# Two weight units done in pairs of pieces, and 30, 30 and 26 pieces in the first three steps, in a hybrid encoder layer on eight cores

## The chip, the cores and the metric

The kernel runs on the 8 cores of one Trainium2 chip. Every core runs the same program on its own share of the queries; the projection stage that this change touches is computed by every core in full. The metric is device time in microseconds (us) of the slowest core, as the median of several runs.

## The reference

One post-norm layer over 2048 tokens of width 1024. What matters here is its first part:

```python
h = x @ w_in                                   # one combined input projection
q, k, v, z, b, a, c_q, c_kv, k_r = jnp.split(h, IN_SPLITS, axis=-1)
qkv = jax.nn.silu(causal_dwconv(jnp.concatenate([q, k, v], -1), conv_w))
...
o_gdn = gated_delta_rule(q, k, v, g, beta)     # scan over chunks of 64 tokens
o_mla = mla_attention(q_nope, q_rope, k_nope, k_rope, v_m)
mix = jnp.concatenate([o_gdn, o_mla], axis=-1) @ w_out
```

In the gated delta rule each chunk needs the solution of a unit lower triangular system, and then a state is carried from chunk to chunk. A SwiGLU network, two layer norms and a gated embedding follow.

## The kernel before

Four stages run one after the other: `prefix` (projection and delta rule, to about 560 us), `latents`, `attention` and `tail`. Only `prefix` is touched.

**Pieces.** The projection works on 4 token blocks of 512 tokens. A unit is one slab of 128 output features for one block: 11 units a block, and 11 more for the last block, 55 in all, numbered 0 to 54. A unit has 8 pieces, one for each 128 rows of the contraction; piece 11.4 is the fifth of unit 11. A piece is three matmuls of 512 columns (lines 699 to 701), since x and the weights are each split into a high and a low part: ScalarE makes the high part (`pre_x_hi` line 1013, `pre_w_hi` line 1022), VectorE the low part (`pre_x_lo` line 1334, `pre_w_lo` line 1338). Units take turns in two PSUM banks, so unit n starts only when ScalarE has emptied the bank of unit n-2 (`leave`, lines 1037 to 1049; `h_free`). Eight x chunks of a block are held split, but only four raw (`pre_x_raw`): SyncE loads chunk j+4 when chunk j has been split (line 441), and a chunk of the next block may be split only when the last unit of this block has used the old one (`x_used`).

**Steps.** Step -1 does the 88 pieces of the first block. Steps 0 to 18 then run a software pipeline over the 16 tiles of 128 tokens: step r starts tile r (transposes, grams, matrix L), lets GpSimd do the forward substitution of tile r-1 (lines 415 to 425), solves tile r-2 on TensorE and advances the state by tile r-3. Each step has 12 points, (r, 0) to (r, 11), and `projection_plan` hands pieces to the points. TensorE, ScalarE, VectorE and SyncE each run their own list in a fixed order. What follows a piece (splitting x, splitting weights, emptying the bank, convolution, loads) is put one or two points behind that piece on its engine.

**The substitution's way.** VectorE makes L of tile m at the end of step m (line 1440). SyncE stores it (line 468), waits for the store and loads its diagonal blocks (line 478); GpSimd substitutes; SyncE stores and reloads the result (lines 482, 529); VectorE spreads it into U (line 1456) at the end of step m+1; TensorE uses it at the start of step m+2 (line 786), for tile 0 at point 3 of step 2, directly ahead of line 802.

Of the kernel before, what the change touches and what calls it, by code (L numbers as in the profile page):

```python
# [50 lines left out]
KD = D_MODEL // P  # L51
# [8 lines left out]
N_FULL = T_CKV + KC  # L60
# [48 lines left out]
GATES_AT = 9  # L109
LATE = TILES - PER_BLOCK  # L110
LATE_PIECES = (22, 22, 22, 22)


def projection_plan():

    units = [(b, m) for b in range(BLOCKS) for m in range(N_FULL)] + [(BLOCKS - 1, m) for m in range(N_FULL, N_IN)]  # L120
    pieces = [(u, k) for u in range(len(units)) for k in range(KD)]
    steps = [(-1, N_FULL * KD)]
    full = len(pieces) - N_FULL * KD - sum(LATE_PIECES)
    steps += [(r, full * (r + 1) // LATE - full * r // LATE) for r in range(LATE)]
    steps += [(LATE + i, count) for i, count in enumerate(LATE_PIECES)]
    end = TILES + 3
    plan = {(r, i): {"pieces": [], "act": [], "dve": []} for r in range(-1, end) for i in range(POINTS)}
    after = lambda at, n: divmod((at[0] * POINTS + at[1]) + n, POINTS)
    n = 0
    for r, count in steps:  # L130
        for i in range(POINTS):
            plan[r, i]["pieces"] = pieces[n + count * i // POINTS:n + count * (i + 1) // POINTS]
        n += count
    assert n == len(pieces)
    convs = []
    for r, i in sorted(plan):
        for u, k in plan[r, i]["pieces"]:
            b, m = units[u]
            one, two = plan[after((r, i), 1)], plan[after((r, i), 2)]
            if m == N_FULL - 1 and b + 1 < BLOCKS:  # L140
                one["act"].append(("x", b + 1, k))
                one["dve"].append(("x", b + 1, k))
            if k == KD - 1:
                one["act"].append(("leave", u, None))
                if u + 3 < len(units):
                    one["act"].append(("w", u + 3, None))
                    one["dve"].append(("w", u + 3, None))
                if u + 5 < len(units):
                    two["act"].append(("load", u + 5, None))
                if T_K <= m < T_CKV or T_Q <= m < T_CQ:  # L150
                    two["dve"].append(("conv", u, None))
                    convs.append((u, after((r, i), 2)))

    for u, at in convs:
        while at[0] >= 0 and at[1] not in SILU_AT[at[0] < LATE:]:
            at = after(at, 1)
        plan[at]["act"].append(("silu", u, None))
    return units, plan


def prefix(nc, a, hT, tables, blocks_L, blocks_U, mix, shared):
# [20 lines left out]
    PI_IN = 3.1415925  # L182
    PRE = 18
    units, plan = projection_plan()
    ALL = len(units)
    with ExitStack() as ctx:
# [2424 lines left out]
```

## Time and profile before

| | us |
|---|---|
| median of 3 runs | 999.27 (995.89 to 1013.22) |
| the profiled execution | 1000.31 |
| its span, slowest core (core 4) | 998.6 |
| the other cores | 984.1 to 994.5 |
| TensorE matmul busy, of the span | 893.5 (89%) |
| VectorE, ScalarE, GpSimd busy | 624.8, 471.3, 266.9 |

The prediction's sum is made against 1000.31. A row of the timeline gives the start, the duration, the engine, the source line, the operation with the tiles that it writes and reads, how many instructions were merged, and in brackets how long the engine had stood idle and who released it. PE is TensorE's matmul, DVE VectorE, ACT ScalarE, POOL GpSimd, SPq and ACTq the DMA issues of SyncE and ScalarE.

### The profile page before, as it was taken

To read this page: it belongs to the slowest core of one execution; us is meant where nothing else is said; L and a number is where in the kernel's file an instruction comes from. 1 tells how busy PE (TensorE), PEld (TensorE's weight loads), DVE (VectorE), ACT (ScalarE), POOL (GpSimd) and SP (SyncE) were. 2 spreads that over 40 slices of the span, in tenths; PEclk is the share of its full clock that TensorE was granted. 3 is DMA by queue.
4 is the path that set the end of the run, shared out by engine and by line. 5 is a ranking of instruction groups with operands and counts; after the bars stand their busy time and mean duration, and the time that the engine had idled before them with its cause. 6 is when DMAs were issued, how large, how long until landed. Compare 5 with 4: busy or idle time off the path is not lost. (4 is left out here: it accounts for less than half of the span.)

```text
span 998.6 us, 15337 instructions; the slowest of 8 cores (984.1 to 998.6 us)
## 1 busy us (share of the span) xinstructions
PE 893.5 (89%) x5442; PEld 775.3 (78%) x5442; DVE 624.8 (63%) x1256; ACT 471.3 (47%) x1053; POOL 266.9 (27%) x564
## 2 busy tenths in 40 slices
PE   5997989989999999988978577899878999999986
PEld 4775768868787878887968456788867999998875
DVE  4674658747876778777657863445448655554473
ACT  4455644735555545565444642333346444444431
POOL 4900464264655454556440400000000000000001
PEclk9997989999999999997998868999989999999999
DMA  7336312432134222424144070000045755656601
GB/s 211 106 106 188 109 57 74 144 92 76 52 83 122 76 58 60 99 78 120 28 132 96 14 219 0 1 1 1 1 156 204 245 186 188 216 189 191 188 0 43
DMA packets 52533, 105.11 MB, mean 105 GB/s; under 512 B 22249, under 2 KB 23017, under 8 KB 52073
## 3 DMA queue, kind: packets, MB, share of 16 engines
q1 hardware_dynamic: 44682, 75.82, 25.5%
q10 hardware_dynamic: 7776, 28.32, 9.5%
q8 instruction: 44, 0.72, 0.3%
q14 instruction: 31, 0.25, 0.1%
HBM read 93.10 MB, written 9.44 MB: 103 GB/s over the span
## 5 line engine op out<-in xcount | busy, mean ns | idle before, releaser
L699 PE MATMUL pre_h<-pre_x_hi,pre_w_lo 128*128 128x512 f32 (+1 forms) x440 | 187.4, 426 | 20.3 <-DVE pre_x_lo L1334 9.0
L700 PE MATMUL pre_h<-pre_x_lo,pre_w_hi 128*128 128x512 f32 (+1 forms) x440 | 168.2, 382 | 0.0
L701 PE MATMUL pre_h<-pre_x_hi,pre_w_hi 128*128 128x512 f32 (+1 forms) x440 | 167.6, 381 | 0.0
L2412 DVE TENSOR_TENSOR tail_w_lo<-early_w_raw,tail_w_hi 128x1024 fp32r<-128x1024 f32 x84 | 101.6, 1223 | 61.1 <-ACT tail_w_hi L2331 61.0
L699 PEld LDWEIGHTS pre_h<-pre_x_hi,pre_w_lo 128*128 128x128 f32 x440 | 86.0, 196 | 39.5 <-DVE pre_x_lo L1334 10.4
L2331 ACT ACTIVATE tail_w_hi<-early_w_raw 128x1024 fp32r<-128x1024 f32 x84 | 87.6, 1055 | 59.0 <-PE tail_low_ps L2273 29.5
L1338 DVE TENSOR_TENSOR pre_w_lo<-pre_w_raw,pre_w_hi 128x1024 fp32r<-128x1024 f32 x55 | 73.1, 1330 | 61.0 <-ACT pre_w_hi L1022 60.8
L2271 PE MATMUL tail_low_ps<-tail_xT_hi,tail_w_lo 128*128 128x256 f32 x352 | 100.6, 286 | 0.7 <-DVE tail_xT_lo L2465 0.7
L2272 PE MATMUL tail_low_ps<-tail_xT_lo,tail_w_hi 128*128 128x256 f32 x352 | 100.4, 285 | 0.0
L2273 PE MATMUL tail_low_ps<-tail_xT_hi,tail_w_hi 128*128 128x256 f32 x352 | 100.4, 285 | 0.0
L701 PEld LDWEIGHTS pre_h<-pre_x_hi,pre_w_hi 128*128 128x128 f32 x440 | 85.6, 195 | 16.9
L700 PEld LDWEIGHTS pre_h<-pre_x_lo,pre_w_hi 128*128 128x128 f32 x440 | 86.4, 196 | 15.4 <-issue 3.8
L1355 DVE SCALAR_TENSOR_TENSOR pre_conv<-pre_h_pad,pre_taps,pre_conv 128x512 f32<-128x512 f32 (+1 forms) x108 | 87.3, 808 | 3.8
L423 POOL TENSOR_TENSOR pre_part<-pre_blk,pre_inv 32x14 f32<-32x14 f32 (+6 forms) x224 | 82.1, 366 | 17.5
L425 POOL TENSOR_TENSOR pre_inv<-pre_inv,pre_part 32x14 f32<-32x14 f32 (+6 forms) x224 | 82.0, 366 | 17.5
L2218 POOL TENSOR_TENSOR tail_sig<-tail_sig,tail_y 128x512 f32<-128x512 f32 x2 | 3.3, 1678 | 255.4 <-DVE tail_sig L2523 255.4
L2271 PEld LDWEIGHTS tail_low_ps<-tail_xT_hi,tail_w_lo 128*128 128x128 f32 x352 | 68.5, 195 | 1.0 <-issue 1.0
L2272 PEld LDWEIGHTS tail_low_ps<-tail_xT_lo,tail_w_hi 128*128 128x128 f32 x352 | 68.5, 195 | 0.0
L2273 PEld LDWEIGHTS tail_low_ps<-tail_xT_hi,tail_w_hi 128*128 128x128 f32 x352 | 68.4, 194 | 0.0
L1022 ACT ACTIVATE pre_w_hi<-pre_w_raw 128x1024 fp32r<-128x1024 f32 x55 | 58.0, 1056 | 3.8 <-DMA pre_w_raw<-w_in 3.8
L415 POOL TENSOR_TENSOR pre_inv<-pre_ident_b,pre_blk 32x256 f32<-32x256 f32 x16 | 14.8, 926 | 149.3 <-DMA pre_blk<-scratch_blocks_L 149.3
L2006 ACT ACTIVATE at_prob<-at_score_ps,at_top 128x512 f32<-128x512 f32 (+1 forms) x32 | 21.1, 672 | 55.8 <-DVE at_top L2052 55.8
(368 smaller groups left out, 2012.5 us busy)
## 6 DMA issues: line engine op xcount, KB each, us to landing
early_w_raw<-w_tail SPq DMA_DIRECT2D x84, 512.0 KB, 3.7
pre_w_raw<-w_in ACTq DMA_DIRECT2D x50, 512.0 KB, 4.1
pre_x_raw<-xT SPq DMA_DIRECT2D x32, 256.0 KB, 5.2
scratch_blocks_L<-pre_L SPq DMA_DIRECT2D x12, 256.0 KB, 2.3
pre_w_raw<-w_in SPq DMA_DIRECT2D x5, 512.0 KB, 5.0
scratch_hT<-pre_lat_out SPq DMA_DIRECT2D x8, 256.0 KB, 5.0
lt_kv_raw<-scratch_hT SPq DMA_DIRECT2D x4, 512.0 KB, 6.0
tail_affine<-affine SPq DMA_DIRECT2D x2, 1024.0 KB, 8.8
```

What stands on the lines that cost most here:

```text
L423: eng.tensor_tensor(to, by, row, ALU.mult).then_inc(inv_step, 1)
L425: eng.tensor_tensor(rest, rest, to, ALU.subtract).then_inc(inv_step, 1)
L699: pe.matmul(acc, w_lo[:, slot, ws], x_hi[:, k, cols], start=(k == 0), stop=False)
L700: pe.matmul(acc, w_hi[:, slot, ws], x_lo[:, k, cols], start=False, stop=False)
L701: op = pe.matmul(acc, w_hi[:, slot, ws], x_hi[:, k, cols], start=False, stop=(k == KD - 1))
L1338: dve.tensor_tensor(w_lo[:, n % W_RING], w_raw[:, n % W_RAW], w_hi[:, n % W_RING].bitcast(F32), ALU.subtract).then_inc(w_lo_done, 1)
L1355: op = dve.scalar_tensor_tensor(to, src, tap, to, ALU.mult, ALU.add)
L2271: pe.matmul(to, w_lo[:, slot, ws], xT_hi[:, k], start=(k == 0), stop=False)
L2272: pe.matmul(to, w_hi[:, slot, ws], xT_lo[:, k], start=False, stop=False)
L2273: op = pe.matmul(to, w_hi[:, slot, ws], xT_hi[:, k], start=False, stop=(k == KD - 1))
L2331: act.activation(w_hi[:, u % RING], w_raw[:, u % RAW], ACT.Copy).then_inc(w_hi_done, 1)
L2412: dve.tensor_tensor(w_lo[:, u % RING], w_raw[:, u % RAW], w_hi[:, u % RING].bitcast(F32), ALU.subtract).then_inc(w_lo_done, 1)
```

## The change

The pieces of units 9 and 10, the last two of the first token block, alternate: 9.0, 10.0, 9.1, 10.1 and so on. And where the 264 pieces of steps 0 to 11 were dealt out evenly, 22 a step, steps 0, 1 and 2 now get 30, 30 and 26, and steps 3 to 11 share the other 178, 19 or 20 each. Steps 12 to 15 keep 22.

```diff
+FIRST_PIECES = (30, 30, 26)
...
     pieces = [(u, k) for u in range(len(units)) for k in range(KD)]
+    pair = KD * (N_FULL - 2)
+    pieces[pair:pair + 2 * KD] = [(N_FULL - 2 + j, k) for k in range(KD) for j in range(2)]
     steps = [(-1, N_FULL * KD)]
-    full = len(pieces) - N_FULL * KD - sum(LATE_PIECES)
-    steps += [(r, full * (r + 1) // LATE - full * r // LATE) for r in range(LATE)]
+    steps += list(enumerate(FIRST_PIECES))
+    full = len(pieces) - N_FULL * KD - sum(FIRST_PIECES) - sum(LATE_PIECES)
+    share = LATE - len(FIRST_PIECES)
+    steps += [(len(FIRST_PIECES) + r, full * (r + 1) // share - full * r // share) for r in range(share)]
```

No instruction is added or removed; all that hangs on a piece moves with it on every engine. Line numbers of the changed kernel are 5 higher. Three places follow.

ScalarE at the change of the first two blocks, before, from unit 8's `leave` (first row) on; line 1049 is the `leave` of unit 9, then of unit 10.

```order
L1039 ACTIVATE pre_h_pad<-pre_h 128x512
L1022 ACTIVATE pre_w_hi<-pre_w_raw 128x1024
L1064 ACTIVATE pre_vT<-pre_conv 128x512
L1180 ACTIVATE pre_vb<-pre_kdec 128x512
L1181 ACTIVATE pre_vb<-pre_kdec 128x512
L1183 ACTIVATE pre_vb<-pre_vb,pre_half_pi 128x512
L1017 DMA pre_w_raw<-w_in 128x1024
L1049 ACTIVATE pre_lat_out<-pre_h 128x512
L1022 ACTIVATE pre_w_hi<-pre_w_raw 128x1024
L1064 ACTIVATE pre_vT<-pre_conv 128x512
L1265 ACT_TABLE_LOAD
L1017 DMA pre_w_raw<-w_in 128x1024
```

The same place of the changed kernel, from the DMA issue on; line 1054 is the `leave`, line 1018 the split of x.

```order
L1022 DMA pre_w_raw<-w_in 128x1024
L1018 ACTIVATE pre_x_hi<-pre_x_raw 128x512 x4
L1069 ACTIVATE pre_vT<-pre_conv 128x512
L1270 ACT_TABLE_LOAD
L1018 ACTIVATE pre_x_hi<-pre_x_raw 128x512 x3
L1054 ACTIVATE pre_lat_out<-pre_h 128x512
L1027 ACTIVATE pre_w_hi<-pre_w_raw 128x1024
L1018 ACTIVATE pre_x_hi<-pre_x_raw 128x512
L1054 ACTIVATE pre_lat_out<-pre_h 128x512
```

Before, all eight splits of block 1 come behind the first list. Now seven of them stand ahead of unit 9's `leave`, for which unit 11 waits.

VectorE from the end of step 2 into step 3, before: L of tile 2 (line 1440), the spread of U of tile 1 (line 1456), then step 3 with the update of U of tile 1 (line 1488).

```order
L1440 SCALAR_TENSOR_TENSOR pre_L<-pre_b,pre_made,pre_dec 128x128 x4
L1490 TENSOR_SCALAR pre_U<-pre_solve 64x2x64 x2
L1456 TENSOR_TENSOR pre_U<-pre_u_blk,pre_diag 128x512
L1338 TENSOR_TENSOR pre_w_lo<-pre_w_raw,pre_w_hi 128x1024
L1501 SCALAR_TENSOR_TENSOR pre_rhs<-pre_step,pre_made,pre_vb 128x128 x4
L1468 STREAM_TRANSPOSE pre_T<-pre_U 128x256 x2
L1477 TENSOR_TENSOR pre_Z<-pre_solve,pre_corner 128x2x64 x2
L1352 TENSOR_SCALAR pre_conv<-pre_h_pad,pre_taps 128x512
L1355 SCALAR_TENSOR_TENSOR pre_conv<-pre_h_pad,pre_taps,pre_conv 128x512 x3
L1488 TENSOR_TENSOR pre_U<-pre_U,pre_solve 128x8x16 x2
```

The same place now.

```order
L1339 TENSOR_TENSOR pre_x_lo<-pre_x_raw,pre_x_hi 128x512
L1445 SCALAR_TENSOR_TENSOR pre_L<-pre_b,pre_made,pre_dec 128x128 x4
L1495 TENSOR_SCALAR pre_U<-pre_solve 64x2x64 x2
L1461 TENSOR_TENSOR pre_U<-pre_u_blk,pre_diag 128x512
L1339 TENSOR_TENSOR pre_x_lo<-pre_x_raw,pre_x_hi 128x512 x2
L1506 SCALAR_TENSOR_TENSOR pre_rhs<-pre_step,pre_made,pre_vb 128x128 x4
L1473 STREAM_TRANSPOSE pre_T<-pre_U 128x256 x2
L1482 TENSOR_TENSOR pre_Z<-pre_solve,pre_corner 128x2x64 x2
L1339 TENSOR_TENSOR pre_x_lo<-pre_x_raw,pre_x_hi 128x512 x5
L1343 TENSOR_TENSOR pre_w_lo<-pre_w_raw,pre_w_hi 128x1024
L1493 TENSOR_TENSOR pre_U<-pre_U,pre_solve 128x8x16 x2
```

The eight splits of block 2, which stood around the border of steps 3 and 4, stand around that of steps 2 and 3, the last five and a weight split ahead of the update of U.

SyncE around the same x loads, before: six x loads, the store of L of tile 3, its four block loads, two x loads.

```order
L455 DMA scratch_hT<-pre_lat_out 128x512
L441 DMA pre_x_raw<-xT 128x512 x6
L468 DMA scratch_blocks_L<-pre_L 128x512
L478 DMA pre_blk<-scratch_blocks_L 8x16x16 x4
L441 DMA pre_x_raw<-xT 128x512 x2
```

Now, with L of tile 2.

```order
L446 DMA pre_x_raw<-xT 128x512
L460 DMA scratch_hT<-pre_lat_out 128x512
L446 DMA pre_x_raw<-xT 128x512 x2
L473 DMA scratch_blocks_L<-pre_L 128x512
L483 DMA pre_blk<-scratch_blocks_L 8x16x16 x4
L446 DMA pre_x_raw<-xT 128x512 x5
```

The first four loads of such a group fetch chunks 4 to 7 of the block that is about to start. Before, all four stood ahead of the store of L; now the fourth stands behind the block loads.

## Rows read from the trace of the kernel before

**Rows 1.** Cores: microseconds from first to last instruction, mean granted TensorE clock.

```profile
core 4: 998.6 us, clock 0.949
```

**Rows 2.** Stretches of core 4: length, busy per engine (instructions), granted clock, DMA.

```profile
127.30:160.70 33.40, 28.39 (x150) 22.77 (x148) 23.26 (x55) 16.43 (x46) 19.11 (x44) 0.90 0.23 68
160.70:187.70 27.00, 26.84 (x167) 22.56 (x166) 21.02 (x53) 14.52 (x41) 12.98 (x31) 1.00 0.30 93
214.80:247.60 32.80, 28.39 (x164) 23.22 (x162) 22.12 (x56) 12.47 (x38) 16.02 (x33) 0.95 0.21 54
```

**Rows 3.** Timeline of TensorE, 69 to 98 us.

```profile
70.12 0.40 PE L699 MATMUL pre_h<-pre_x_hi,pre_w_lo 128*128 128x512 f32 x1
...
70.83 0.39 PE L699 MATMUL pre_h<-pre_x_hi,pre_w_lo 128*128 128x512 f32 x1
...
91.31 0.79 PE L699 MATMUL pre_h<-pre_x_hi,pre_w_lo 128*128 128x512 f32 x1 [6.80 <-DVE pre_x_lo L1334]
...
97.32 0.39 PE L699 MATMUL pre_h<-pre_x_hi,pre_w_lo 128*128 128x512 f32 x1
```

**Rows 4.** Timeline of ScalarE, 71 to 93 us.

```profile
71.97 0.59 ACT L1039 ACTIVATE pre_h_pad<-pre_h 128x512 f32<-128x512 f32 x1
...
76.47 0.58 ACT L1049 ACTIVATE pre_lat_out<-pre_h 128x512 f32<-128x512 f32 x1
...
89.90 2.63 ACT L1013 ACTIVATE pre_x_hi<-pre_x_raw 128x512 fp32r<-128x512 f32 x4 [7.73 <-DMA pre_x_raw<-xT]
```

**Rows 5.** Timeline of VectorE, 69 to 95 us.

```profile
75.66 2.33 DVE L1355 SCALAR_TENSOR_TENSOR pre_conv<-pre_h_pad,pre_taps,pre_conv 128x512 f32<-128x512 f32 x3
...
80.64 2.50 DVE L1334 TENSOR_TENSOR pre_x_lo<-pre_x_raw,pre_x_hi 128x512 fp32r<-128x512 f32 x4 [1.38 <-ACT pre_x_hi L1013]
```

**Rows 6.** Issue to landing of the eight x loads at 81 to 93 us.

```profile
DMA to landing us min/median/max: 2.9/7.1/8.7
```

**Rows 7.** DMA issues: count, KB each, median us to landing, at 183 and at 197 us.

```profile
pre_x_raw<-xT SPq DMA_DIRECT2D x2, 256.0 KB, 3.3
...
pre_x_raw<-xT SPq DMA_DIRECT2D x2, 256.0 KB, 4.9
```

**Rows 8.** Timeline of TensorE: the gram of tile 0, and the first solve.

```profile
105.62 1.05 PE L767 MATMUL pre_b<-pre_kT 128*128 128x128 f32 x8
...
135.07 1.10 PE L786 MATMUL pre_solve<-pre_U,pre_L 128*128 128x64 f32 x8 [2.24 <-DVE pre_U L1456]
138.69 1.97 PE L802 MATMUL pre_solve<-pre_Z,pre_T 128*128 128x64 f32 x8 [2.51 <-DVE pre_Z L1477]
```

**Rows 9.** Timeline of SyncE, 180 to 203 us.

```profile
190.22 0.45 SPq L468 DMA_DIRECT2D scratch_blocks_L<-pre_L  x1
195.15 1.74 SPq L478 DMA_DIRECT2D pre_blk<-scratch_blocks_L  x4
196.93 0.83 SPq L441 DMA_DIRECT2D pre_x_raw<-xT  x2
```

**Rows 10.** The same for a step without x loads.

```profile
158.98 0.34 SPq L468 DMA_DIRECT2D scratch_blocks_L<-pre_L  x1
161.31 1.38 SPq L478 DMA_DIRECT2D pre_blk<-scratch_blocks_L  x4
```

**Rows 11.** Weight split on ScalarE and VectorE, update of U, second solve on TensorE.

```profile
192.97 1.05 ACT L1022 ACTIVATE pre_w_hi<-pre_w_raw 128x1024 fp32r<-128x1024 f32 x1
...
194.04 1.23 DVE L1338 TENSOR_TENSOR pre_w_lo<-pre_w_raw,pre_w_hi 128x1024 fp32r<-128x1024 f32 x1 [0.66 <-ACT pre_w_hi L1022]
...
168.48 0.29 DVE L1488 TENSOR_TENSOR pre_U<-pre_U,pre_solve 128x128 f32<-128x128 f32 x1 [2.56 <-PE pre_solve L802]
...
172.47 1.00 PE L786 MATMUL pre_solve<-pre_U,pre_L 128*128 128x64 f32 x8
```

**Rows 12.** Timeline of TensorE, 214 to 226 us.

```profile
219.58 1.58 PE L786 MATMUL pre_solve<-pre_U,pre_L 128*128 128x64 f32 x8 [3.83 <-DVE pre_U L1456]
```

**Rows 13.** Who waited for whom, 0 to 560 us: total, times, longest.

```profile
PE pre_step L821 <- DVE pre_rhs L1501: 2.1, 4, 1.0
```

## The prediction

> **What bounds the kernel.** I read the spans of the cores first: the slowest, core 4, is 998.6 us long [rows 1], so 1.7 us of the profiled 1000.31 lie around it. 1000.31 is 1.04 above the median of 999.27, and the sum is made against it. TensorE's matmuls are busy for 89% of that span, so only what it doesn't do in the prefix can be gained: waits, and time at the half clock. Next the stretches of the first steps, cut where a step's first transposes stand. Step 3 (from 160.70) has hardly a gap in 27.00 us and a granted clock of 1.00; step 2 (from 127.30) takes 33.40 at 0.90, step 5 (from 214.80) 32.80 at 0.95 [rows 2]. Then the timeline of TensorE at the places where it stands: 6.80 us at 91.31 for a split of x [rows 3], 2.24 and 2.51 us in the first solve of tile 0 [rows 8], 3.83 us in step 5 for the U of tile 3 [rows 12]. The reader should see in these rows that each long wait is for something that began at a time of its own (a load, a substitution), and that pieces are the only filler. A piece takes 0.70 us (70.83 less 70.12, [rows 3]).
>
> The number of pieces is the same before and after. What the first steps have more, steps 3 to 11 have less, so the work cancels and only five waits and their clock count.
>
> **A, the end of the first block.** Before, the split of x1.0 starts on VectorE at 80.64 [rows 5], since x may be split only when the block's last unit has used it; the load into its raw buffer follows, takes between 2.9 and 8.7 us [rows 6], and TensorE stands until 91.31. Now 9.k and 10.k use chunk k together, so the splits start when unit 8's convolution ends, at 75.66 + 2.33 = 78.0 [rows 5], and at 2.50 / 4 = 0.63 each the loads of x1.4 to x1.6 are issued at 78.7, 79.3 and 79.9. Against that stand two new waits. Piece 10.0 needs unit 8's bank, free at 71.97 + 0.59 = 72.6 [rows 4], where TensorE is there at 70.8: the 15 pieces from there end at 72.6 + 10.5 = 83.1. Unit 11 needs unit 9's bank, and ScalarE empties it only behind the split of x1.6 (the order above). For the landing I take 5.0 us, below the median of 7.1 since the four loads now run without the other four among them. Then x1.6 is there at 84.9, its split (2.63 / 4 = 0.66) and the `leave` (0.58) [rows 4] end at 86.2, and TensorE waits 3.1 us. Unit 11 then takes 8 x 0.70 = 5.6, some 0.5 (an estimate) for splits that come just behind, and a loss to the clock. Before, the four pieces from 91.31 to 97.32 [rows 3] took 6.0 instead of 2.8, so 3.2 went to the half clock after a stand of 6.80; after 3.1 I take half of it, 1.7. Unit 12 starts at 94.0 instead of 97.32: **-3.3**. With a landing of 2.9 and no loss of clock it would start at 90.2 (-7.1); with 8.7 and the whole 3.2 at 99.2 (+1.9).
>
> **B, step 2's first solve.** 16 pieces more lie in steps 0 and 1 and one more ahead of the solve: 17 x 0.70 = 11.9 us of cover. Without the stand TensorE came there at 135.07 - 2.24 = 132.8 [rows 8]; now at 132.8 + 11.9 - 3.3 = 141.4. The gram from which L of tile 0 comes is at 105.62, and 29.4 us later U is there [rows 8]; seven of the added pieces stand ahead of the gram, so U comes at 105.6 + 4.9 - 3.3 + 29.4 = 136.6, 4.8 us early. The 2.24 goes. Of the 2.51 behind it a part stays, as VectorE's Z still lies between the two solves; I estimate 1.0. The clock of 0.90 over 33.40 us [rows 2] is a loss of 3.3, and these two stands precede it; I give back 3.1. Together 2.24 + 1.51 + 3.1: **-6.8**. All of it would be -8.0; with the clock unmoved -3.7.
>
> **C, step 3, a wait that the change makes.** VectorE's update of tile 1's U now stands behind the last five splits of block 2 and a weight split, and the second solve on TensorE waits for that U; behind the solve are queued the rest of the step's pieces and its state. The last of these splits, x2.7, hangs on a load that SyncE now issues behind the store of L of tile 2 and its four block loads, and SyncE holds there until the store has landed. Rows of steps with and without x loads price it. The store was issued 190.22 - 187.70 = 2.5 us into its step; the block loads came 4.93 later, and the next x load 1.78 after them [rows 2, 9]: 9.2 us into the step. It lands in 4.9 [rows 7]; then come the split on ScalarE (0.66), unit 21's `leave` (0.58) [rows 4], the weight split's high part (1.05), its low part (1.23) and the update of U (0.29) [rows 11], 3.8 together. U is ready 17.9 us into the step. TensorE came to the second solve at 172.47 - 160.70 = 11.8 [rows 2, 11], and with two pieces less at 10.4. It waits 7.5. Stands of this kind are followed by a loss of clock of (1 - 0.95) x 32.80 = 1.6 in step 5 and of 3.3 in step 2 [rows 2]; I take 2.0, near step 5's, which also has one long stand. **+9.5**. Bound below: the store and the block loads as when SyncE has no x loads, 2.33 + 1.38 [rows 10], the landing 3.3 [rows 7]: U at 13.3, wait 2.9, no loss of clock, +2.9. Bound above: a landing of 8.7 [rows 6]: wait 11.3, clock 3.3, +14.6.
>
> The row shows 4.9 us for a load of 256 KB beside the step's other traffic and 3.3 for one with less [rows 7]. The Trainium skill, "DMA: Bandwidth & Descriptors", section "Anatomy of one DMA — SWDGE (gpsimd) path", fits transfers that GpSimd issues by 2.0 us plus the bytes over 436 thousand per us; an estimate from it for 256 KB is 2.6 us, by which C would be about +2.9 and the sum about 990. These loads are SyncE's and were seen at neither so short a time, and the row decides.
>
> **D, step 5.** Before, the store and the block loads of tile 3's L stood behind six x loads on SyncE, and TensorE waited 3.83 for its U [rows 12]. Now the x loads lie a step earlier. The wait goes, and the 1.6 of clock behind it: **-5.4**. The slowest core sets the time; the others are shorter by at least 4.1 us (998.6 less 994.5 in the table), so should this wait be core 4's alone, the gain could be as low as 0 for the next core.
>
> **E, steps 3 to 11.** They have 178 / 9 = 19.8 pieces instead of 22, 2.2 x 0.70 = 1.5 us less cover in each, 13.9 in all. Where a step is set by VectorE's and GpSimd's chain and not by TensorE, its length stays and this is lost. The prefix now has few such waits: state products waited for VectorE 4 times, 2.1 us in all [rows 13]. I take it that one such wait will stand in each of the nine steps, 9 x 2.1 / 4 = 4.7, less the 2.1: **+2.6**. Bounds 0 and, if every step keeps its length, 13.9.
>
> Sum: -3.3 - 6.8 + 9.5 - 5.4 + 2.6 = -3.4, so 1000.3 - 3.4 = **996.9 us**.
>
> **Rivals.** First, *transfers land as quickly as in quiet steps*. For it speaks that the group of x loads is now cut in two by the block loads; against it that the step still moves everything [rows 2]. C is 2.9 and the time 990.3; with A at its best too, 986.5. Second, the other side: *x2.7 lands late*, as in the first block [rows 6]. The wait at step 3's second solve is 11.3, C is 14.6 and the time 1002.0. It decides from the point where C exceeds 12.9, that is a wait above 9.6 with 3.3 of clock, or a landing above 7.0 us. The median of 7.1 in the first block speaks for it, the medians at the later border (3.3 and 4.9) against it [rows 6, 7]. Third, *the chain bounds steps 3 to 11*: E is 13.9, the time 1008.2. Step 3's matmuls are busy 26.84 of 27.00 us and VectorE only 22.56 [rows 2], which speaks against it. Fourth, *the moved pieces don't do what they are there for*: step 2's clock stays low (B -3.7) and the wait in step 5 is found again (D 0), as tile 3's U has its own traffic. The time is 1005.2. Against it speaks that 11.9 us of cover stand against 4.75 of waits [rows 8].
>
> **How the numbers follow.** The forecast has a chance of 0.45, the first rival 0.22, the second 0.17, the third and the fourth 0.08 each. The time named is the forecast's, 996.9, whose own range is 992 to 1001. The range for 8 in 10 runs from 986 (the first rival with A's best) to 1007 (up to nearly the third). A measurement of this kernel tells about 2% from no change, 20 us: faster than that needs all of A, B and D at their best, 7.1 + 8.0 + 5.4 = 20.5, with nothing paid in step 3, 0.03; slower needs +20, the third rival and the second with little gained, 0.03; within 0.94.
>
> **What will show it.** In the changed profile: a wait of about 1.8 us at piece 10.0 and one of about 3 at unit 11's start, no 6.8 one. No wait at step 2's first solve and a clock near 1.00 there. A wait of about 7 at step 3's second solve, on VectorE's U, with the half clock after it; if it is below 3 the first rival holds, above 9.6 the second. No 3.8 in step 5. Steps 3 to 11 about 25.4 us long; if they are still 27, the third rival holds. Wrong it would be most of all if another chain, which now runs under cover, becomes late in steps 0 to 2.

## The result, and the profile of the changed kernel

The changed kernel took 1009.88 us (median of 4 runs, 1007.13 to 1013.43) against 1006.25 for the kernel before in its runs beside them; the ratio is **1.0109, 95% interval 1.0063 to 1.0156**: about 1% slower, and outside the stated range of 986 to 1007. (In some executions of any kernel on this chip two or more cores run at a lower granted clock for a stretch, in the profiled ones always behind `prefix`, and as the ratios leave out only part of these executions, a column below gives beside each ratio the mean span of the *undisturbed cores*, those with a mean granted clock of 0.935 or more.) By these spans the changed kernel is 8.7 us longer, 1000.5 against 991.8. The profiled execution took 1007.13 us, with core 1 the slowest, where core 4 was it before [rows 1].

Cores of the changed kernel, as in [rows 1]:

```profile
core 1: 1005.4 us, clock 0.951
...
core 4: 993.6 us, clock 0.957
```

Where the time went is best seen in the times at which TensorE reaches a step, called places here, as means over the eight cores of the two profiled executions (worked out from each core's timeline; the last column is the gain or loss of the stretch after the pieces that it has more or less, at 0.70 us each, are taken off):

| start of | before | changed | stretch ending there, pieces apart |
|---|---|---|---|
| unit 12 | 96.0 | 92.9 | -3.1 (term A) |
| step 3 | 159.2 | 167.4 | 8.2 - 20 x 0.70 + 3.1 = -2.7 (B) |
| step 4 | 186.1 | 199.6 | 5.3 + 3 x 0.70 = +7.4 (C) |
| step 6 | 244.9 | 250.4 | -8.0 + 4 x 0.70 = -5.2 (D) |
| step 12 | 409.9 | 413.0 | -2.4 + 13 x 0.70 = +6.7 (E) |
| step 14 | 459.6 | 464.9 | +2.2, the same pieces (not forecast) |
| latents | 566.1 (latest core 570.0) | 571.6 (580.5) | |

The stretches of core 1 in the changed kernel, with the columns of [rows 2]: steps 2, 3, 4, 5, 7 and 13.

```profile
135.69:169.89 34.20, 30.96 (x161) 24.89 (x160) 24.29 (x57) 16.43 (x46) 17.46 (x33) 0.90 0.25 65
169.89:201.94 32.05, 27.82 (x158) 23.04 (x157) 17.01 (x50) 16.49 (x43) 12.96 (x31) 0.89 0.48 153
201.94:226.98 25.04, 25.04 (x157) 20.84 (x156) 20.32 (x48) 12.25 (x36) 15.23 (x31) 1.00 0.25 69
226.98:252.77 25.79, 25.34 (x158) 20.77 (x156) 18.63 (x52) 15.18 (x40) 15.54 (x31) 1.00 0.22 65
278.97:307.43 28.46, 25.03 (x158) 20.81 (x157) 19.51 (x57) 15.72 (x41) 15.54 (x31) 1.00 0.38 114
...
434.56:470.48 35.92, 26.87 (x168) 25.06 (x165) 22.12 (x61) 16.90 (x40) 17.41 (x46) 0.76 0.27 79
```

Step 2 is as long, and its clock as low, as before [rows 2], though its first solve waits no more. Step 3, full before (26.84 of 27.00 us), has lost 5 us and its clock. Steps 4 and 5 are clean. Step 13 of this core takes 35.92 us; the longest of any core before was 29.6.

**The end of the first block** (timelines of TensorE and ScalarE, core 1; compare [rows 3, 4]):

```profile
71.91 0.47 PE L704 MATMUL pre_h<-pre_x_hi,pre_w_lo 128*128 128x512 f32 x1 [1.72 <-ACT pre_h_pad L1044]
...
85.59 0.77 PE L704 MATMUL pre_h<-pre_x_hi,pre_w_lo 128*128 128x512 f32 x1 [2.94 <-issue]
```

```profile
84.37 0.63 ACT L1018 ACTIVATE pre_x_hi<-pre_x_raw 128x512 fp32r<-128x512 f32 x1 [2.31 <-DMA pre_x_raw<-xT]
84.91 0.58 ACT L1054 ACTIVATE pre_lat_out<-pre_h 128x512 f32<-128x512 f32 x1
```

The 6.8 us stand is gone; 1.72 stand at piece 10.0 and 2.94 at 11.0, the latter until the `leave` of unit 9 that ScalarE does behind the split of x1.6.

**Step 2** (timelines of TensorE and VectorE, core 1; compare [rows 8]):

```profile
141.72 1.00 PE L791 MATMUL pre_solve<-pre_U,pre_L 128*128 128x64 f32 x8
142.66 1.10 PE L807 MATMUL pre_solve<-pre_Z,pre_T 128*128 128x64 f32 x8
...
150.56 1.97 PE L791 MATMUL pre_solve<-pre_U,pre_L 128*128 128x64 f32 x8 [3.24 <-DVE pre_U L1493]
```

```profile
143.48 2.33 DVE L1360 SCALAR_TENSOR_TENSOR pre_conv<-pre_h_pad,pre_taps,pre_conv 128x512 f32<-128x512 f32 x3
145.73 1.22 DVE L1343 TENSOR_TENSOR pre_w_lo<-pre_w_raw,pre_w_hi 128x1024 fp32r<-128x1024 f32 x1
146.86 1.08 DVE L1357 TENSOR_SCALAR pre_conv<-pre_h_pad,pre_taps 128x512 f32<-128x512 f32 x1
147.98 2.33 DVE L1360 SCALAR_TENSOR_TENSOR pre_conv<-pre_h_pad,pre_taps,pre_conv 128x512 f32<-128x512 f32 x3
150.22 0.48 DVE L1493 TENSOR_TENSOR pre_U<-pre_U,pre_solve 128x128 f32<-128x128 f32 x2
```

The first solve runs at 141.72 without a wait, and the Z behind it too. Then VectorE does two convolutions and a weight split before the update of U for which the second solve waits, 3.24 us. The y of the solve was there at 142.66 + 1.10 = 143.8, the update came 6.4 us later.

**Step 3** (timelines of SyncE, VectorE and TensorE, core 1):

```profile
171.72 0.43 SPq L473 DMA_DIRECT2D scratch_blocks_L<-pre_L  x1
175.79 1.76 SPq L483 DMA_DIRECT2D pre_blk<-scratch_blocks_L  x4
177.59 5.21 SPq L446 DMA_DIRECT2D pre_x_raw<-xT  x5
```

```profile
181.76 0.69 DVE L1339 TENSOR_TENSOR pre_x_lo<-pre_x_raw,pre_x_hi 128x512 fp32r<-128x512 f32 x1 [5.26 <-ACT pre_x_hi L1018]
183.19 1.23 DVE L1343 TENSOR_TENSOR pre_w_lo<-pre_w_raw,pre_w_hi 128x1024 fp32r<-128x1024 f32 x1 [0.74 <-ACT pre_w_hi L1027]
184.33 0.48 DVE L1493 TENSOR_TENSOR pre_U<-pre_U,pre_solve 128x128 f32<-128x128 f32 x2
```

```profile
184.66 1.97 PE L791 MATMUL pre_solve<-pre_U,pre_L 128*128 128x64 f32 x8 [4.24 <-DVE pre_U L1493]
```

This is the forecast wait link by link: store, block loads, x2.7's load, its split (VectorE stands 5.26 us for it), unit 24's split, U, and TensorE after 4.24 us.

**Step 7** (timelines of VectorE and TensorE, core 1): the same at the next block's end, at the third solve, with the last splits of block 3 and unit 35's weight split ahead of the second update of U.

```profile
298.01 1.34 DVE L1339 TENSOR_TENSOR pre_x_lo<-pre_x_raw,pre_x_hi 128x512 fp32r<-128x512 f32 x2
299.28 1.28 DVE L1343 TENSOR_TENSOR pre_w_lo<-pre_w_raw,pre_w_hi 128x1024 fp32r<-128x1024 f32 x1
300.48 0.47 DVE L1493 TENSOR_TENSOR pre_U<-pre_U,pre_solve 128x128 f32<-128x128 f32 x2
```

```profile
300.81 0.30 PE L795 MATMUL pre_solve<-lt_ident,pre_U 64*64 64x64 f32 x2 [2.31 <-DVE pre_U L1493]
```

**Steps 11 to 13** (timelines of SyncE and ScalarE, core 1, then core 4, where TensorE has no long wait at the start of step 13; and TensorE there on core 1). ACTq is ScalarE's weight load, line 487 the store of the substitution's result, line 534 its reload:

```profile
407.20 0.33 ACTq L1022 DMA_DIRECT2D pre_w_raw<-w_in  x1
...
408.53 0.32 SPq L487 DMA_DIRECT2D scratch_blocks_U<-pre_inv  x1
...
411.24 0.39 SPq L534 DMA_DIRECT2D pre_u_blk<-scratch_blocks_U  x1
...
412.21 0.43 SPq L473 DMA_DIRECT2D scratch_blocks_L<-pre_L  x1
417.06 1.75 SPq L483 DMA_DIRECT2D pre_blk<-scratch_blocks_L  x4
```

```profile
405.21 0.32 SPq L487 DMA_DIRECT2D scratch_blocks_U<-pre_inv  x1
406.30 0.33 ACTq L1022 DMA_DIRECT2D pre_w_raw<-w_in  x1
406.69 0.39 SPq L534 DMA_DIRECT2D pre_u_blk<-scratch_blocks_U  x1
...
409.83 0.33 SPq L473 DMA_DIRECT2D scratch_blocks_L<-pre_L  x1
412.06 1.38 SPq L483 DMA_DIRECT2D pre_blk<-scratch_blocks_L  x4
```

```profile
440.12 1.97 PE L791 MATMUL pre_solve<-pre_U,pre_L 128*128 128x64 f32 x8 [4.96 <-DVE pre_U L1461]
```

On core 1 tile 10's substitution ends so late in step 11 that its reload and a latent store go out just ahead of the store of tile 11's L. That store takes 417.06 - 412.21 = 4.85 us to land, where on core 4 it takes 412.06 - 409.83 = 2.23. Tile 11's U is then late for step 13, TensorE stands 4.96 us, and the step's clock falls to 0.76 (0.88 on this core before).

The rows show one thing more. On core 1 ScalarE's weight load went out 1.33 us ahead of the store of tile 10's result, which took 411.24 - 408.53 = 2.71 us; on core 4 it went out 1.09 behind it, and the store took 1.48. So it is on all eight cores: 2.7 to 3.6 us on the five with the weight load ahead, 1.5 on the three with it behind. In the five kernels below with 20 pieces in steps 9 to 11, the 19 cores with a step 13 of 33 us or more are all among the 28 with the weight load ahead; on the other 12 it takes 29.6 at most. No run moved the weight load alone, so that it is the cause is not shown.

### The profile page after: what moved, and what is told of

The parts are those of the page before. It is cut to its first block and busy times, and to the rows that moved or that the text cites. A ratio compares the mean times of both kernels' runs of the same rounds, so it can differ in the third digit from the quotient of the medians.

```text
span 1005.4 us, 15333 instructions; the slowest of 8 cores (989.8 to 1005.4 us)
## 1 busy us (share of the span) xinstructions
PE 894.9 (89%) x5442; PEld 776.9 (77%) x5442; DVE 620.4 (62%) x1256; ACT 466.1 (46%) x1049; POOL 276.8 (28%) x564
## 5 line engine op out<-in xcount | busy, mean ns | idle before, releaser
L2336 ACT ACTIVATE tail_w_hi<-early_w_raw 128x1024 fp32r<-128x1024 f32 x84 | 87.3, 1055 | 57.2 <-PE tail_low_ps L2278 29.7
L428 POOL TENSOR_TENSOR pre_part<-pre_blk,pre_inv 32x14 f32<-32x14 f32 (+6 forms) x224 | 88.0, 393 | 17.6
L1360 DVE SCALAR_TENSOR_TENSOR pre_conv<-pre_h_pad,pre_taps,pre_conv 128x512 f32<-128x512 f32 (+1 forms) x108 | 83.1, 769 | 3.8
L420 POOL TENSOR_TENSOR pre_inv<-pre_ident_b,pre_blk 32x256 f32<-32x256 f32 x16 | 17.4, 1088 | 158.2 <-DMA pre_blk<-scratch_blocks_L 158.2
```

The source lines that it names most:

```text
L428: eng.tensor_tensor(to, by, row, ALU.mult).then_inc(inv_step, 1)
L1360: op = dve.scalar_tensor_tensor(to, src, tap, to, ALU.mult, ALU.add)
L2336: act.activation(w_hi[:, u % RING], w_raw[:, u % RAW], ACT.Copy).then_inc(w_hi_done, 1)
```

## The experiments

All times below are means over the eight cores of each kernel's profiled execution, at the same places as above; the ratios are of the kernel's time to that of the kernel before on the same chip, with the 95% interval. The last column is the mean span of the undisturbed cores over all executions; its difference from the kernel before is known to 1 or 1.5 us, for the changed kernel to 2 (estimates by resampling the executions). The places come from one execution each: five kernels whose work is the same up to unit 12 (changed, early_u, border, ahead, late_cover) reach it at 90.4 to 92.9, so a difference of 2 us between two of these kernels shows little by itself.

| kernel | unit 12 | step 4 | step 12 | step 14 | ratio | undisturbed cores |
|---|---|---|---|---|---|---|
| before | 96.0 | 186.1 | 409.9 | 459.6 | 1 | 991.8 |
| changed | 92.9 | 199.6 | 413.0 | 464.9 | 1.0109 (1.0063 to 1.0156) | 1000.5 |
| pair_only | 92.3 | 183.4 | 406.9 | 457.3 | 1.0015 (0.9947 to 1.0083) | 990.3 |
| first_only | 96.1 | 203.0 | 416.9 | 469.6 | 1.0139 (1.0039 to 1.0239) | 1003.7 |
| early_u | 91.6 | 190.4 | 406.5 | 459.0 | 0.9983 (0.9935 to 1.0032) | 993.7 |
| border | 90.4 | 193.2 | 406.9 | 457.0 | 0.9956 (0.9872 to 1.0041) | 992.0 |
| leave_first | 88.9 | 196.3 | 410.4 | 464.8 | 0.9993 (0.9939 to 1.0046) | 997.5 |
| ahead | 91.2 | 189.9 | 403.7 | 456.5 | 0.9951 (0.9895 to 1.0006) | 992.3 |
| pair_ahead | 92.4 | 184.6 | 409.3 | 459.4 | no interval | 991.2 |
| kept_border | 92.1 | 183.0 | 407.4 | 457.2 | 0.9894 (0.9776 to 1.0013) | 989.3 |
| kept_leave | 88.7 | 182.1 | 407.0 | 456.8 | 0.9890 (0.9823 to 0.9957) | 988.6 |
| even_leave | 89.0 | 182.0 | 405.4 | 455.3 | 0.9842 (0.9781 to 0.9902) | 988.2 |
| late_cover | 91.9 | 198.0 | 410.2 | 460.5 | 0.9954 (0.9886 to 1.0023) | 992.6 |
| all_three | 89.1 | 188.6 | 404.8 | 455.7 | 0.9968 (0.9899 to 1.0037) | 988.4 |

### The two parts apart: pair_only and first_only

```diff
-FIRST_PIECES = (30, 30, 26)
+FIRST_PIECES = (22, 22, 22)      pair_only
...
-    pair = KD * (N_FULL - 2)      first_only
-    pieces[pair:pair + 2 * KD] = [(N_FULL - 2 + j, k) for k in range(KD) for j in range(2)]
```

> Units 9 and 10 in pairs, but 22 pieces in each of steps 0 to 11 as before. The pair alone brought unit 12's start from a mean of 96.0 us to 92.9 in the two profiles. If that gain is the pair's and nothing gives it back, unit 12 starts at about 93 (with 22 pieces in step 0 too) and the kernel takes 3 us less than before, ratio 0.997, with the later steps as before (steps 4 and 5 about 29 us, step 7 about 27). Rival: step 2's solve waits for a substitution that starts no earlier, and eats the gain: step 2 grows by 3 us and the time is that of before.

> Only the 30, 30 and 26 pieces, the first block's pieces in the old order. If the two parts add, this is the changed kernel plus 3 us: ratio about 1.014, the waits of 3.2 us in step 2, 4.2 to 5.3 in step 3 and 2.5 in step 7 as in the changed kernel. Rival: the 30, 30, 26 need the earlier x of the pair, so that the loss is larger than the sum (over 1.02); or the pair itself is the loss, so that this is as fast as before.

With the pairs alone unit 12 starts 3.7 us earlier, step 12 3.0 and step 14 2.3: the gain of A is the pairs', and most of it lasts. With the numbers alone unit 12 starts where it did, and step 14 is 10.0 us late. -2.3 and +10.0 make +7.7, where the changed kernel has +5.3. **The loss is that of 30, 30 and 26.** The ratio does not tell pair_only from the kernel before; by the undisturbed cores it is 1.4 us shorter, and first_only 11.9 longer.

### The waits of steps 2 and 3: early_u

```diff
+                if r in (2, 3):
+                    s_u(n, 0)
+                    s_t(n, 1)
                 along(r, 2)
...
                 along(r, 3)
-                if solve:
+                if solve and r not in (2, 3):
                     s_u(n, 0)
                     s_t(n, 1)
```

> The changed kernel with VectorE's first update of U (and the transposes behind it) two points earlier in steps 2 and 3, ahead of unit 21's weight split and unit 18's convolution in step 2 and of the split of x2.7 and unit 24's weight split in step 3. Theory: TensorE's two new waits there (3.2 and 4.8 us by mean of cores, with 2.4 and 3.0 us lost to the clock) are for VectorE's queue alone; both go, steps 2 and 3 take about 28 and 24.5 us instead of 33.3 and 32.2, 10 to 13 us less than the changed kernel up to the start of step 4. Rival: what is late is the solve itself or the load, and the waits turn up a few us later in the same steps (at the third solve or at a piece of unit 22), so that less than 4 us are gained.

Steps 2 and 3 took 31.8 and 25.8 us (means), where the changed kernel takes 33.3 and 32.2: 7.9 us less, and step 4 starts 9.2 earlier (1.3 of it from before step 2). Stretches of core 1:

```profile
128.49:161.32 32.83, 30.75 (x161) 24.77 (x160) 25.54 (x59) 18.47 (x49) 17.58 (x33) 0.90 0.32 92
161.32:187.20 25.88, 25.04 (x158) 20.98 (x157) 16.82 (x47) 14.39 (x40) 12.75 (x31) 1.00 0.53 155
```

Step 3 is mended: its clock is 1.00, and x2.7, which is on ScalarE 10.6 us into the step (11.2 in the changed kernel), costs 0.66 us at piece 22.7 (at most 1.5 on any core). As means of the cores it is there 1.6 us earlier and the wait 3.9 us shorter (4.5 to 0.7), so VectorE's order made most of that wait. Step 2 is not: the wait is found again one solve later, behind unit 19's convolution, and the clock stays at 0.90 (timeline of TensorE, core 1):

```profile
151.22 0.42 PE L795 MATMUL pre_solve<-lt_ident,pre_U 64*64 64x64 f32 x2 [2.08 <-DVE pre_U L1493]
```

The theory held for step 3, the rival for most of step 2.

### Where in a step the block ends: border

```diff
-FIRST_PIECES = (30, 30, 26)
+FIRST_PIECES = (30, 30, 28, 17, 18, 17, 18, 18)
```

> The changed kernel with 30, 30 and 28 pieces in steps 0 to 2, 17 or 18 in steps 3 to 7 and 22 in steps 8 to 11: the last piece of token block 1 ends step 2 and that of block 2 ends step 7, as block ends stood at the ends of steps 3 and 7 before, but steps 3 to 7 have still fewer pieces. Theory (the place of the block's end in the step): the waits at step 3's second solve and step 7's third go, step 3 takes 24 us or less instead of 32, step 7 25 instead of 30; prefix 8 to 12 us shorter than the changed kernel. Rival (cover): steps 3 to 7 have 2.2 pieces, 1.5 us, less again and are set by the chain of VectorE and GpSimd: each stays at 25 us or more and each shows waits of 1 to 3 us, so that the gain at the two places is lost in between.

The waits at step 3's second solve and step 7's third went: 26.9 us for step 3 (32.2 in the changed kernel, 24 or less expected), 24.6 for step 7 (29.9). But step 5 got 1.8 us of waits and step 6 a new one of 3.9, so that step 6 took 31.5 us, and step 14 starts 7.9 us earlier than in the changed kernel. In step 6 a convolution and the gates of the next block stand ahead of VectorE's copy of Z, with one piece of cover on TensorE (timelines of VectorE and TensorE, core 1):

```profile
258.78 3.61 DVE L1360 SCALAR_TENSOR_TENSOR pre_conv<-pre_h_pad,pre_taps,pre_conv 128x512 f32<-128x512 f32 x2
...
264.05 0.46 DVE L1485 COPY pre_Z<-pre_solve 64x128 f32<-64x128 f32 x2
```

```profile
264.37 1.11 PE L809 MATMUL pre_solve<-pre_Z,pre_T 64*64 64x64 f32 x8 [3.94 <-DVE pre_Z L1485]
```

Both theories had a part: the place of the block's end makes the waits of steps 3 and 7, and steps of 17 or 18 pieces make waits of their own. In this kernel steps 8 to 11 have 22 pieces, and step 13 takes 28.5 us with no core over 29.7.

### The bank of unit 9: leave_first

```diff
+    plan[0, 0]["act"].sort(key=lambda w: w[:2] != ("leave", N_FULL - 2))
```

> The changed kernel with one line more in the planner: at the first point of step 0, ScalarE empties unit 9's bank ahead of the splits of x1.4 to x1.6 instead of behind them. Theory: the stand of 2.3 to 2.9 us ahead of unit 11's first piece (mean 2.5) is for that bank alone; it falls to about 0.7 (the time of one emptying), and of the 1.8 to 2.2 us so gained 1 to 2 us are left at unit 12's start, as no x is late (91 to 92 us against 92.9). Rival: the splits of x1.4 to x1.6 are then late, and TensorE stands as long at pieces 11.4 to 11.6, so unit 12 starts where it did. Nothing else changes; in the time of the kernel this is hardly seen.

More than expected: the stand at unit 11 is gone (TensorE, core 1; the line is one higher), with the 1.3 us (mean) that went to the clock behind it, and unit 12 starts at 88.9, 4.0 us earlier. x was not late.

```profile
83.83 0.40 PE L705 MATMUL pre_h<-pre_x_hi,pre_w_lo 128*128 128x512 f32 x1
...
84.73 0.47 PE L705 MATMUL pre_h<-pre_x_hi,pre_w_lo 128*128 128x512 f32 x1
```

Of the 4.0 us, 2.6 are left at step 12, and none at step 14, as step 13 took 32.8 us here (30.2 in the changed kernel). By the undisturbed cores of all executions it is 3.0 us shorter than the changed kernel (997.5 against 1000.5), so this one step 13 says little.

### Every update of U early: ahead and pair_ahead

The edit of early_u, and in steps 2 to 11:

```diff
+                if solve and r < LATE:
+                    s_u(n, 1)
                 along(r, 7)
-                if solve:
+                if solve and r >= LATE:
                     s_u(n, 1)
```

> The changed kernel with early updates of U in steps 2 and 3 (as in the run before it) and, in all steps 2 to 11, VectorE's second update of U ahead of what point 7 of the plan brings (in step 7 the splits of x3.6 and x3.7 and unit 35's weight split, in step 2 unit 19's convolution). Theory (the waits are VectorE's queue at the block's end): step 7 falls from 30 to 31 us to about 26.5, step 2 from 31.8 to about 29; the mean start of the last stage but two (latents) is 6 to 8 us earlier than with the early updates alone (565.6), at 558 to 560, and the kernel is 0.8% faster than before, 0.992. Rival (cover): with 19 or 20 pieces the steps are set by the chain, so what step 7 gains is lost again in steps 8 to 13, and the latents start at 563 or later.

> The same placing of the two updates of U, with the pairs and 22 pieces in every step. The kernel before has at these places no split and no long wait but in step 2, so by the theory hardly anything is gained against the pairs alone (latents at a mean of 562.6): 561 to 563. If the placing itself is worth several us in any plan (rival), latents start at 559 or earlier.

ahead: step 2 fell to 29.5 us and step 7 to 28.2, step 12 starts at 403.7, and the latents at 561.8, between what the two theories said. Step 13 stayed scattered (30.9 mean, 35.4 at most). pair_ahead shows no worth of the placing by itself: with 22 pieces a step, step 14 starts 2.1 us later than with the pairs alone, and the latents at 565.9, so that even the first expectation was too good. The early updates only mend what the changed plan broke.

### Cover at the end of the pipeline: late_cover

```diff
-FIRST_PIECES = (30, 30, 26)
+FIRST_PIECES = (30, 30, 26, 18, 19, 18, 19, 19, 19)
```

> The changed kernel with 22 pieces in steps 9 to 11, as before the change, and 18 or 19 in steps 3 to 8. Theory (cover): with 20 pieces steps 9 to 11 are as long as with 22 (79.9 against 81.2 us together) and leave tile 11's L too close behind tile 10's substitution, so that step 13 has up to 35.9 us. With 22 pieces steps 9 to 11 take 81 us, step 13 28.5 and no core over 30; steps 3 to 8, with 5 pieces (3.5 us) less than in the changed kernel, give back only half of that or less. Rival (pieces are pieces): steps 9 to 11 are 4 us longer than in the changed kernel, steps 3 to 8 are 3.5 us shorter, and step 13 is as long and as scattered as there.

Stretches of core 1, steps 9, 10, 11 and 13 of late_cover:

```profile
331.36:357.89 26.53, 26.53 (x163) 21.90 (x162) 19.00 (x51) 12.91 (x38) 15.30 (x31) 1.00 0.22 65
357.89:385.92 28.03, 27.14 (x167) 22.25 (x166) 23.21 (x58) 15.60 (x46) 15.27 (x31) 1.00 0.22 70
385.92:412.71 26.79, 26.79 (x167) 22.57 (x166) 19.09 (x51) 15.30 (x40) 13.06 (x31) 1.00 0.28 83
434.15:463.45 29.30, 23.97 (x168) 22.05 (x166) 20.34 (x59) 16.89 (x40) 16.20 (x41) 0.84 0.33 103
```

and steps 9 to 11 of the changed kernel, same core, with two pieces less in each:

```profile
332.47:361.52 29.05, 26.98 (x157) 22.10 (x156) 21.33 (x51) 15.82 (x42) 13.73 (x31) 0.94 0.22 68
361.52:386.91 25.39, 25.39 (x161) 21.16 (x160) 19.76 (x54) 11.14 (x38) 15.27 (x31) 1.00 0.17 49
386.91:413.86 26.95, 25.71 (x162) 21.31 (x160) 18.36 (x52) 16.08 (x41) 14.01 (x31) 1.00 0.28 86
```

81.4 us on this core either way. By the means, steps 9 to 11 take 81.5 us with 66 pieces and 79.9 with 60: six pieces (the expectation counts five), 4.2 us of work, cost 1.6, and steps 12 and 13 together are 1.6 shorter with them (50.3 against 51.9), step 13 28.4 with no core over 29.3. **There the pieces are free.** Steps 3 to 8, on the other hand, gave 3.4 of the 4.2 us of the six pieces taken from them (165.7 to 162.3), against the theory's "half or less": where the block ends leave room, a piece costs its time. The undisturbed cores take 992.6 us in place of 1000.5.

### Fewer pieces moved, and the three faults mended together: kept_border, kept_leave, even_leave, all_three

```diff
-FIRST_PIECES = (30, 30, 26)
+FIRST_PIECES = (26, 26, 18, 18)      kept_border; kept_leave with the sort of leave_first
+FIRST_PIECES = (24, 24, 20, 20)      even_leave, with the sort
```

all_three is ahead, leave_first and late_cover together.

> The pairs with 26, 26, 18 and 18 pieces in steps 0 to 3 and 22 in steps 4 to 11: the pieces come from steps 2 and 3 alone, so that the ends of the token blocks stay at the ends of steps 3 and 7, and steps 8 to 13 keep their cover. Theory: step 2's first wait (3.4 us with the pairs alone) goes with 8 pieces, 5.6 us, more ahead of it, with part of the half clock (4.0 us) behind; steps 4 to 13 are as with the pairs alone, and the latents start 3 to 6 us earlier, at 557 to 560, the kernel about 0.7% faster than before. Rival: steps 2 and 3 with 18 pieces stand for the chain as steps 5 and 6 did with 17 and 18 (1.8 and 5.1 us), so that nothing is gained.

> 26, 26, 18 and 18 pieces in steps 0 to 3, then 22, with ScalarE emptying unit 9's bank ahead of the splits of x1.4 to x1.6. If the two gains add: unit 12 starts at about 89 to 90 us (92.1 without the second), the latents at a mean of 561 (563.8 without), some 5 us ahead of the kernel before (566.1), the ratio about 0.994. Rival: the earlier start is eaten by the wait for tile 2's U at the start of step 4 (6.4 us on one core), which has a time of its own; then latents stay at 563 to 564.

> The same with 24, 24, 20 and 20 pieces. Steps 2 and 3 keep more cover, step 2's first solve has 5 pieces, 3.5 us, less of it than with 30, 30 and 26 and 4 pieces, 2.8 us, more than with the pairs alone, where it waited 3.4. If the wait at the start of step 4 comes from the 18 pieces of step 3 (SyncE's x loads standing behind a substitution that ends relatively later), it falls from a step 4 of 31.5 us mean to 29, and the latents start at 559 to 561. If not, this is as the run with 26, 26, 18 and 18.

> The changed kernel with its three faults mended together: unit 9's bank emptied ahead of the splits of x, both updates of U early, and 22 pieces in steps 9 to 11 (18 or 19 in steps 3 to 8). If the causes are separate, the gains add: step 12 starts at a mean of 400 to 402 us (413.0 in the changed kernel, 403.7 with the early updates alone, 409.9 before the change), step 13 takes 28.5 us with no core over 30.5, step 14 starts at 451 to 454 (464.9; 459.6 before), and the kernel takes about 986 to 992, ratio 0.985 to 0.99. Rival: steps 3 to 8 with 18 or 19 pieces are then set by the chain, each at 25 us or more, so that step 14 starts at 456 or later and nothing is gained on the version with 24, 24, 20 and 20 pieces (455.3).

kept_border: step 2 fell to 29.1 us (34.1 with the pairs alone, with four pieces, 2.8 us, more), but step 4 rose from 29.1 to 31.5, and step 14 gained nothing on pair_only (457.2, 457.3). kept_leave, as its rival said, lost most of the earlier start again: 3.4 us at unit 12, 0.4 at step 14. even_leave starts step 14 at 455.3, and the latents at 562.8, not at 559 to 561. Its ratio of 0.9842, and 0.9890 for kept_leave, say too much: the undisturbed cores take 988.2 and 988.6 us against 991.8, 0.4% and 0.3% less, where the pairs alone take 990.3. Its step 4 fell to 30.6, not to 29, and on four of the cores TensorE stands 4.1 to 4.8 us there for VectorE's `pre_rhs`, not for tile 2's U. On core 1 a split of x stands ahead of `pre_rhs` and waits 3.68 us for its high part, much as in term C. So the share of step 3's pieces is not settled. In all_three the gains added at the ends (step 13 28.4 us, no core over 29.2) but not between: steps 6 and 7 took 30.1 and 30.0 us, and step 14 starts at 455.7, 9.2 us ahead of the changed kernel and no better than even_leave, as the rival said. Its ratio of 0.9968 missed the 0.985 to 0.99 expected; its undisturbed cores, 988.4, are level with those of even_leave.

## Why the prediction was wrong, point by point

The sum said -3.4; the same terms measured, as means of the cores, make -3.1 - 2.7 + 7.4 - 5.2 + 6.7 + 2.2 = +5.3 at step 14. (In the fourth rival's sum, 1005.2 should be 1005.4; nothing hangs on it.)

- **A, -3.3, measured -3.1 (to -5.6 in the five kernels named above): right.** 1.72 us at piece 10.0 (1.8 forecast), 2.94 at 11.0 on core 1 (3.1), with the half clock after it. leave_first shows that it was the bank, by ScalarE's order, and not x.
- **B, -6.8, measured -2.7: wrong.** Its arithmetic held: TensorE came to the first solve at 141.7 on core 1 (141.4 forecast), and the two waits of 2.24 and 2.51 [rows 8] went. The gain is below the least that it named, 3.7. The step that failed is "these two stands precede it; I give back 3.1" with nothing put in their place; "another chain [...] becomes late in steps 0 to 2" was named as a way to be wrong, but not priced. I looked for what else stands on VectorE ahead of U in step 3 and not in step 2, where the plan now puts two convolutions and a weight split at points 0 to 3. 3.24 us of wait and 2.4 us of clock (mean) stand there. early_u, which moves that update, only hands the wait to the next solve; ahead, which moves the next too, takes the clock's loss from 2.4 to 0.4 us and the step to 29.5.
- **C, +9.5, measured +7.4: the mechanism right, the size a little large.** TensorE came 10.5 us into the step (10.4 forecast). U was ready 14.8 us in, not 17.9: the store went out 1.8 us in and not 2.5, the block loads came 4.07 after it and not 4.93, and x2.7 was on ScalarE 3.5 us after the load's issue (2.7 to 3.7 by core), not 4.9. The wait was 4.2 to 5.3 us by core, not 7.5; the clock took 3.0 (mean) and not 2.0. The Trainium skill, "DMA: Bandwidth & Descriptors", section "Anatomy of one DMA — SWDGE (gpsimd) path", gives by its fit, made for transfers that GpSimd issues, an estimate of 2.6 us for 256 KB; the trace shows 3.5 for this load, nearer to that and to the quiet row of [rows 7] than to the 4.9 that I took, and the measurement decides.
- **D, -5.4, measured -5.2: right on core 4, by the mean partly luck.** Step 5 of core 4 fell from 32.8 to 25.7 us with two pieces, 1.4 us, less: -5.7. Cores 1 and 7 had the same wait, 3.5 and 3.7 us, the other five at most 1.1, so step 5 gained 2.5 by the mean. The other 2.7 came from step 4, where waits of 2.0 us by the mean (none on core 4) went that the prediction had not named. Steps 4 and 5 now take 25.0 and 25.7 us, 25.8 at most on any core.
- **E, +2.6, measured +6.7: wrong in size and in kind.** The step that failed is "one such wait will stand in each of the nine steps, 9 x 2.1 / 4". 5.2 of the 6.7 lie in step 7 alone (29.9 us against 26.8, with three pieces, 2.1 us, less): it is C once more, at the end of block 2, which the change moved from the end of step 7 into its middle. I had priced the block's end in step 3 and not looked for the next one. Steps 9 to 11 lost 2.9 (79.9 us against 81.2 with six pieces less), as the third rival had it, but only there (late_cover); steps 6 and 8 gained 1.5.
- **Not in the sum: steps 12 and 13, +2.2 by mean, and 8.3 in step 13 of core 1 (35.9 us against 27.7).** I stopped at step 11, where the numbers of the plan are equal again. Step 10 is 2.2 us shorter, and its store of L of tile 10 took 3.8 to 5.0 us to land, where it took 2.0 to 2.1 before; so the substitution of tile 10, though itself no longer (14.4 to 15.9 us, 16.2 to 16.9 before), ended 18.8 to 21.8 us into step 11 and not 17.8 to 18.2, and on five cores its reload went out just ahead of the store of tile 11's L. This term scatters by core (step 13: 27.6 to 35.9 us), and the slowest core sets the time: the latents start 5.5 us later by the mean, but 10.5 later on the latest core. In the nine kernels here, the one before among them, with 22 pieces in steps 9 to 11, step 13 takes 28.1 to 28.5 us by mean; in the five with 20 it takes 30.2 to 32.8.

Of the rivals none came alone. x2.7 landed nearly as quickly as the first rival had it, but the wait was 4.2 to 5.3 us and not 2.9; "x2.7 lands late" did not come; "the chain bounds steps 3 to 11" came in three steps of nine; of the fourth, step 2's low clock came, by another wait than the old one, and the wait in step 5 went. The side was missed because every term that was looked for was found, and the new waits in steps 2, 7 and 13 were not looked for.

The half clock followed most of these stands: that of step 3 on all eight cores, that of step 2 on seven, those of unit 11 and step 7 on six each. The Trainium skill, "TensorE: Matmul & The Clock Gate", section "HAM oscillation — how this bites in real kernels", tells of waits between bursts of matmuls after which each burst starts at half rate; the trace agrees for one such wait (step 3 of core 1: 4.24 us of it, then 0.89 of the clock over the step, and 1.00 where early_u took the wait away).

## What to carry to other kernels

Where a table of counts moves work along a fixed order, list every place at which a moved item lands on each engine's queue ahead of something that the bound engine waits for, at every period of the pattern (here each block's end, steps 3 and 7) and in the steps behind the table's last changed number. Filler that is taken from a step pays only where the filler set that step's length; where a chain beside it does, the step keeps its length and hands its lateness on. Before a wait is covered, ask what stands next in the waiter's queue: here the solve behind it took over the wait and its clock.

## What was not expected of the hardware

The same 256 KB store of L landed in 2.23 us on one core and 4.85 on another (SyncE's rows above), within one execution. On the five cores where the latent store, also of 256 KB, had gone out 0.54 us ahead of it and the reload of U about 1 us ahead, it took 3.1 to 4.9 us; on the three where the latent store had gone out 2.7 us or more ahead, 2.1 to 2.2. As no run moved one of these transfers alone, this is an agreement and not a shown cause. And in step 7 TensorE stood 2.3 to 3.0 us, and six of the eight cores then show the half clock, two of them not.
